# The order of GpSimd's table building in a state-space stage: the expanded input matrix first

### What is the reference?

```python
lb_re = mag * jnp.cos(lam_im * dt)          # one step of decay and rotation
lb_im = mag * jnp.sin(lam_im * dt)
...
bu_re = jnp.einsum('btgc,gpc->btgp', ug, bb_re)
bu_im = jnp.einsum('btgc,gpc->btgp', ug, bb_im)
...
_, _, hr, hi = lax.associative_scan(combine, (a_re, a_im, bu_re, bu_im), axis=1)
y = (jnp.einsum('btgp,gcp->btgc', hr, c_re) - jnp.einsum('btgp,gcp->btgc', hi, c_im)
     + d.reshape(S5_GROUPS, S5_GROUP) * ug).reshape(B, T, S5_WIDTH)
```

### What was edited?

The block that builds XP, with the wait for the last readers of XP ahead of it, moves from the end of a quarter's table building to its start. The operations and their sizes stay as they are. The count that tells the others that the tables are there now sits on the last operation on OT.

```diff
             rc, rs, ot = RC[q % 2], RS[q % 2], OT[q % 2]
 
+            if q:
+                pool.wait_ge(s5_pe, s5_at("gk", q))
+            sh = [128, 8, 8, 16]
+            t6 = SCR[:, :].rearrange("p (g j c) -> p g j c", j=8, c=16)
+            tt(XP[:, :, :, :], BB[:, gs, :].unsqueeze(2).to_broadcast(sh), PWD[:, 0, gs, :].unsqueeze(3).to_broadcast(sh), M)
+            tt(t6, IBB[:, gs, :].unsqueeze(2).to_broadcast(sh), PWD[:, 1, gs, :].unsqueeze(3).to_broadcast(sh), M)
+            tt(XP[:, :, :, :], XP[:, :, :, :], t6, AD)
             if q >= 2:
                 pool.wait_ge(s5_h, q - 1)
...
-                tt(ot[:, o4, :, :], ot[:, o4, :, :], t9, SU_)
-
-            if q:
-                pool.wait_ge(s5_pe, s5_at("gk", q))
-            sh = [128, 8, 8, 16]
-            t6 = SCR[:, :].rearrange("p (g j c) -> p g j c", j=8, c=16)
-            tt(XP[:, :, :, :], BB[:, gs, :].unsqueeze(2).to_broadcast(sh), PWD[:, 0, gs, :].unsqueeze(3).to_broadcast(sh), M)
-            tt(t6, IBB[:, gs, :].unsqueeze(2).to_broadcast(sh), PWD[:, 1, gs, :].unsqueeze(3).to_broadcast(sh), M)
-            nc.gpsimd.tensor_tensor(XP[:, :, :, :], XP[:, :, :, :], t6, AD).then_inc(s5_tables, 1)
+                last = nc.gpsimd.tensor_tensor(ot[:, o4, :, :], ot[:, o4, :, :], t9, SU_)
+                if half:
+                    last.then_inc(s5_tables, 1)
+                else:
+                    st.link(last)
+
             pool.wait_ge(s5_tables, q + 1)
```

### What did one profiled run look like?

How to read it: one execution, slowest core, us unless ns; L and a number is a source line. 1 busy time by engine, 2 the same in 40 slices (tenths; PEclk the granted TensorE clock), 3 DMA queues, 4 the chain that set the end, 5 groups by cost and what they waited for, 6 DMA issues and landing times. The chain is left out here.

```text
span 2179.2 us, 35597 instructions
## 1 busy us (share of the span) xinstructions
PE 2132.4 (98%) x15110; PEld 2086.2 (96%) x15110; DVE 1244.8 (57%) x1664; ACT 752.2 (35%) x1072; POOL 293.4 (13%) x464
## 2 busy tenths in 40 slices
PE   7999999999999999999999999999999999999997
PEld 6899999999999999999999997999999999999996
DVE  6514656434456364235643232579999999854446
ACT  6312334332422322333322134344444444411113
POOL 6688920000000000000000000000000000000001
PEclk9999999999999999999999999999999999999999
DMA  7322115122422122335322143222222222343222
GB/s 274 124 69 73 62 55 182 49 95 79 147 100 79 70 89 80 116 126 184 126 85 80 49 184 155 78 78 75 87 72 82 77 73 82 134 166 117 87 68 78
DMA packets 66420, 222.81 MB, mean 102 GB/s; under 512 B 7584, under 2 KB 13136, under 8 KB 62576
## 3 DMA queue, kind: packets, MB, share of 16 engines
q1 hardware_dynamic: 46432, 130.15, 18.0%
q0 software_dynamic: 14688, 62.06, 7.6%
q10 hardware_dynamic: 5184, 28.98, 3.3%
HBM read 168.38 MB, written 51.78 MB: 101 GB/s over the span
## 5 line engine op out<-in xcount | busy, mean ns | idle before, releaser
L305 PE MATMUL ps<-XH,WH 128*128 128x352 f32 (+1 forms) x1752 | 566.5, 325 | 5.5 <-ACT STAGE L365 3.1
L306 PE MATMUL ps<-XL,WH 128*128 128x352 f32 (+1 forms) x1560 | 491.8, 320 | 0.0
L308 PE MATMUL ps<-XH,WL 128*128 128x352 f32 (+1 forms) x1752 | 371.1, 320 | 0.0
L305 PEld LDWEIGHTS ps<-XH,WH 128*128 128x128 f32 x1752 | 330.1, 188 | 14.3 <-issue 10.2
L299 DVE TENSOR_TENSOR WL<-WRAW,WH 128x1024 fp32r<-128x1024 f32 x133 | 166.5, 1252 | 270.9 <-ACT WH L294 269.3
L306 PEld LDWEIGHTS ps<-XL,WH 128*128 128x128 f32 x1560 | 294.3, 189 | 0.1
L308 PEld LDWEIGHTS ps<-XH,WL 128*128 128x128 f32 x1752 | 292.4, 188 | 0.0
L294 ACT ACTIVATE WH<-WRAW 128x1024 fp32r<-128x1024 f32 x133 | 140.7, 1058 | 330.7 <-PE ps L308 309.5
L305 PE MATMUL ps<-HX,WH 128*128 128x352 f32 (+1 forms) x480 | 153.2, 320 | 2.7 <-DVE XD L3361 2.2
L306 PE MATMUL ps<-HX,WH 128*128 128x352 f32 (+1 forms) x480 | 151.4, 321 | 0.0
L2766 PE MATMUL ps<-B,WQ 128*128 128x258 f32 x528 | 138.2, 283 | 0.6 <-DVE WQ L3178 0.6
(11 more groups left out here) (620 smaller groups left out, 4648.0 us busy)
## 6 DMA issues: line engine op xcount, KB each, us to landing
WRAW<-in_wslabs SPq DMA_DIRECT2D x133, 512.0 KB, 3.6
WRAW<-in_wup SPq DMA_DIRECT2D x88, 256.0 KB, 2.6
scratch_spill<-STAGE SPq DMA_DIRECT2D x40, 516.0 KB, 2.7
ZS<-scratch_spill POOLq DMA_DIRECT2D x24, 516.0 KB, 5.3
scratch_h<-HOUT ACTq DMA_DIRECT2D x22, 516.0 KB, 3.0
HRAW<-scratch_h POOLq DMA_DIRECT2D x22, 516.0 KB, 6.0
XIN<-in_xT SPq DMA_DIRECT2D x8, 516.0 KB, 4.6
XR<-in_xT ACTq DMA_DIRECT2D x2, 2064.0 KB, 8.6
```

Of the source, the lines that this page charges most:

```text
L305: pe.matmul(out[t], WH[:, slot, w, :], xh(k, t), start=(k == 0), stop=False)
L306: pe.matmul(out[t], WH[:, slot, w, :], xl(k, t), start=False, stop=False)
L308: last = pe.matmul(out[t], WL[:, slot, w, :], xh(k, t), start=False, stop=(k == nk - 1))
```

### How long did it take before?

| | before |
|---|---|
| median of 3 runs | 2180.3 us |
| profiled execution: time, span | 2181.24 us, 2179.2 us |
| TensorE matmuls busy | 2132.4 us (98%) |
| VectorE busy | 1244.8 us (57%) |
| ScalarE busy | 752.2 us (35%) |
| GpSimd busy | 293.4 us (13%) |
| mean granted TensorE clock | 0.992 of full speed |
| GpSimd busy by slices of 1/40 of the span (54.5 us), in tenths, the first eight | 6 6 8 8 9 2 0 0 |

### What happened to the run time?

The kernel now needs 1.3% more time.

The change makes the kernel slower: 2208.3 us median of 5 runs (2205.8 to 2209.3) against 2178.9 us of before in 5 runs (2173.5 to 2180.7), a ratio of 1.0133 with a 95% interval of 1.012 to 1.0145, or 26 to 32 us. The range of the prediction ended at 2201 us.

What follows compares the result with a forecast made beforehand. TensorE was taken as the bound; GpSimd's blocks in lockstep with its XP reads add 18.5 us of new waiting, less an estimated 2 to 3 us saved. That gave 2196.5 us, range 2189 to 2201.

Steps and rivals of the forecast that it cites:

- TensorE is the bound and the tables come early before the change: Table stage before: TensorE hardly idles; GpSimd finishes last-quarter tables at 287.6 us, TensorE first reads XP at 293.2.
- Lockstep, and a chain through GpSimd that sets the end: Quarters 1 to 3: each block must fit between TensorE's XP reads; last tables at 311.7 us, wanted at 293.2.
- The read of XP between two blocks taken as 2.7 us, as at full clock: TensorE's XP read, first transpose to last product, lasts 2.7 us; counted twice between the three blocks.
- Nothing lost behind the last wait: After the last quarter's tables: nothing gives the delay back, TensorE stays the bound; no further loss was priced.
- Two to three microseconds saved because blocks meet VectorE differently: GpSimd's blocks meet VectorE's scans with other, smaller operations, saving an estimated 2 to 3 us.
- the plain sum: Whole kernel: time before plus 18.5 us of new waiting, without the estimated saving: 2198.8 us.
- Three waits of about 5, 8 and 5 us: TensorE's new waiting for tables ahead of quarters 1 to 3, in three pieces, 18.5 us in all.
- The strongest way to no loss: GpSimd's blocks shorten to 37.3 us as pausing TensorE leaves VectorE quiet; time stays 2180 us; within 0.2% given 4%.

Runs made afterwards that it cites:

- the three other kernels: Change with second XP buffer, 2176.5 us; change with wait and XP operations between sines and OT, 2186.0 us; change with 50 matmuls ahead of each wait, 2200.0 us.

### Why was the prediction right in its mechanism and wrong in its size?

**The main cause.** GpSimd builds a quarter's tables in a block of 43.4 us. With the wait for XP's readers at the start of the block, the whole block has to run between TensorE's last read of the only XP buffer and its next first read, about 35 us of TensorE's own work (176.0 to 211.3 us in the first of these gaps). The two engines take turns. TensorE waited for tables three times, 20.6 us in all, where it never did before, and behind the waits its clock stayed at half for 10.4, 9.3 and 8.3 us of work. With the wait moved to the start alone and the old order kept, the kernel took 2206.3 us against 2179.3 of before; with the new order and a second XP buffer it took 2176.5. So the place of the wait makes the loss, and the order of the operations no part of it that can be told.

**TensorE is the bound and the tables come early before the change: right.** In that trace they were ready 5.6 to 16.7 us ahead of their first read.

**Lockstep, and a chain through GpSimd that sets the end: right.** The forecast for the start of TensorE's last first-read of XP was 176.1 + 3 x 43.4 + 2 x 2.7 = 311.7 us: the end of the first read, three blocks, and two reads between them. The trace has 317.5 against 293.2 before. The blocks were forecast at 43.4 us and lasted 43.6, 43.5 and 43.4.

**The read of XP between two blocks taken as 2.7 us, as at full clock: wrong.** This is the largest term that was mis-sized: the work behind each wait was priced at full clock. It took 5.2 us both times (1.97 us of transposes, products of 3.43 instead of 1.86), for the granted clock was 0.50 when TensorE came back from its wait. Together with their hand-overs the two reads account for 5.4 of the missing 5.8 us: GpSimd's last operation of a block ended at 219.7 and its next block began at 225.1, again 268.7 and 274.1. With 50 matmuls put into each of the waits the products took 1.86 us again (the clock stayed at 1.00 behind two of the three waits and was at half for some 3.4 us behind the other), and the kernel took 2200.0 us in spite of the added work. In the same rounds the kernel with the wait moved alone took 2206.3 us. So the clock's share of the loss is at least about 6 of some 28 us, shown by a run; the waits are most of the rest.

**Nothing lost behind the last wait: wrong, by an amount that stays open.** From the start of the last first-read of XP to the end of the span went 1886.0 us before and 1888.6 after, 2.6 us more. Here too the work began at half clock, for 8.3 us, which by the rows of the reads (1.86 us against 3.43) costs about 4 us, an estimate. But this part differs between traces for other reasons too. It took 1886.1 us with the wait moved alone, which has such a stretch as well, and 1882.8 to 1882.9 in the three other kernels, where the last wait is gone or filled. Before the change the clock was at 0.77 over 560 to 580 us and at 0.91 in three more windows of 20 us, far behind this stage, and such windows are not the same in every trace.

**Two to three microseconds saved because blocks meet VectorE differently: wrong.** The blocks took 43.6, 43.5 and 43.4 us; the forecast had taken 43.4 for each before this discount (they had been 44.3, 43.4 and 43.3 before the change). Smaller operations of GpSimd were held up beside VectorE's scan as well (the scan ran from 186.69 to 188.98 us):

```profile
186.81 2.18 POOL L929 TENSOR_TENSOR SCR<-RS,WP 128x16 f32<-128x16 f32 x1
189.07 0.22 POOL L929 TENSOR_TENSOR RS<-SCR 128x16 f32<-128x16 f32 x1
```

This discount moved the forecast from 2198.8, the plain sum, to 2196.5, and away from the measured time.

**Three waits of about 5, 8 and 5 us: the sum near, in part by luck, the parts not.** They were 8.5, 5.9 and 6.3, together 20.6 against 18.5; two things were left out of the forecast: the work at half clock, and other waits of TensorE that fell away. The first was longer since TensorE arrived at 211.3 us and not at 214.5. In the trace before, GpSimd's large products ran beside VectorE's scan and held VectorE up: the scan took 3.14 us against 2.29 after the change, and the product of its output and the cosines 2.95 against 1.28. TensorE waited 1.3 us for the states and then had a stretch at a clock of 0.58.

```profile
192.79 2.95 DVE L1045 TENSOR_TENSOR T<-USU,RC 128x1024 f32<-128x1024 f32 x1
...
198.67 1.95 PE L1154 MATMUL ps<-US,BT 128*128 128x8 f32 x16 [1.32 <-DVE HST L1077]
```

After the change both are gone. The account of the stage from the first to the last first-read sets three quarters of 38.0 us aside, which is what a quarter took with two XP buffers where TensorE neither waited nor slowed (37.9 and 38.0). After the change 30.3 us are left: 20.6 of waits, and 9.7, which fits the 10.4 and 9.3 us at half clock behind the first two waits, about half of which is lost. Before it 5.9 are left: 2.3 of waits for the states, and the rest fits 6.9 us at half clock. The difference is 24.4 us; the start of the last first-read moved by 24.3. With the 2.6 us behind it that is the 26.9 us between the two profiled spans.

**The whole miss.** From 2196.5 to 2208.3 us are 11.8: 5.4 from the two slow reads, 2.6 behind the last wait, 2.3 from the discount, and about 1.5 from blocks a little longer than 43.4 us and from a profiled execution of before that took 0.9 us more than the 2180.3 the forecast started from.

**The strongest way to no loss did not happen.** It was that blocks shrink to 37.3 us, because VectorE is quiet while TensorE pauses. VectorE was quiet in the pauses (busy 0.03 of 4 us over 212 to 216 us), yet the blocks did not fall below 43.4 us.

### What carries over to other kernels?

A wait for a single buffer belongs right ahead of the operation that writes it: everything behind the wait is work that can no longer run ahead, and it is free only while it fits between the consumer's last read and its next first read. When a forecast puts a new pause of some microseconds on TensorE, price the work behind it at half clock too, up to where rows of the same kernel show full clock again; here 20.6 us of pauses brought 28.0 us of work at half clock (10.4, 9.3 and 8.3), about half of it lost. Before a helper engine's order is changed, look at what its large operations will run beside: VectorE's two-input operations paid for it here.

### What did the runs show of the hardware that was not expected?

- Behind an idle stretch of 8.45 us the granted clock was 0.50 and stayed there for 10.4 us of continuous work (219.8 to about 230.2 us), longer than the pause itself. Behind pauses of 5.9 and 6.3 us it was 9.3 and 8.3 us.
- A pause of 1.3 us of TensorE with 16 matmuls of 8 columns behind it, in the trace before, was followed by a stretch at a clock of 0.58:

```profile
196.00:200.00 4.00, 2.68 (x21) 2.40 (x19) 3.93 (x3) 0.00 (x0) 3.92 (x2) 1.00 0.00 0
200.00:204.00 4.00, 4.00 (x23) 4.00 (x23) 1.94 (x6) 0.00 (x0) 3.10 (x13) 0.58 0.00 0
```
- Such short pauses did not always end so. With matmuls put into the waits, two pauses of 0.49 us stood ahead of the same transposes and products: behind the first the clock stayed at 1.00, behind the second it was at half for about 3.4 us. With two XP buffers a pause of 1.1 us ahead of the same 8-column matmuls left it at 1.00.
- Work that nobody needs made a kernel faster: 150 matmuls in TensorE's waits, with everything else as after the change, gave 2200.0 us instead of 2208.3 (2206.3 for the kernel with the wait moved alone, in the same rounds).
- GpSimd's large products (576 and 1024 columns) lengthened VectorE's operations with two inputs in SBUF, its small cosine and sine steps much less: VectorE was busy 15.9 us less after the change (1244.8 to 1228.9), with the same instructions. GpSimd is held up in its turn: a step of 16 columns took 2.18 us beside VectorE's scan and 0.22 without it.
